# Sums of squares of the delta stage's queries and keys: high and low parts with rounded ones in place of one fp32 matmul

**Profiler page.** The page is one execution under the profiler, slowest core; times in us unless marked ns, Lnnn a source line. Parts: engine busy times, 40 slices in busy tenths (PEclk is TensorE's granted clock), DMA queues, the critical chain, the costliest instruction groups (busy, mean ns, idle before and its releaser), DMA issues.

```text
span 2396.0 us, 31921 instructions
## 1 busy us (share of the span) xinstructions
PE 2350.1 (98%) x12225; PEld 2010.3 (84%) x12225; DVE 1560.1 (65%) x2097; ACT 1124.0 (47%) x1516; POOL 34.9 (1%) x79
## 2 busy tenths in 40 slices
PE   8999999999999999999999999999999999999998
PEld 8999988778888888888889888887888888888886
DVE  6767785676666666755587657766766666666556
ACT  4446654454444444444465445546444444444443
POOL 1000000100000000000000000000000000000000
PEclk9999999999999999999999999999999999999999
DMA  7555442735555555655546643245555555565553
GB/s 266 183 186 190 163 141 88 286 138 193 193 193 193 193 193 193 228 193 193 193 161 225 214 161 106 88 158 177 176 199 194 193 191 195 194 218 203 193 193 111
DMA packets 180441, 440.08 MB, mean 184 GB/s; under 512 B 7304, under 2 KB 19728, under 8 KB 166016
## 3 DMA queue, kind: packets, MB, share of 16 engines
q1 hardware_dynamic: 177984, 425.75, 51.2%
q0 software_dynamic: 2368, 13.13, 1.4%
HBM read 436.74 MB, written 2.11 MB: 183 GB/s over the span
## 4 chain that ended last, share of the span: by engine, by line
PE 89%; DVE 6%; ACT 3%; issue 1%; DMA 1%; SPq 0%; DVEq 0%; ACTq 0%
PE bank L1909 28%; PE bank L1911 28%; PE bank L1910 28%; PE bank L2199 1%; DVE w_lo L1177 1%; PE bank L2423 1%; ACT w_hi L669 1%; PE bank L2396 1%; PE bank L2174 1%; DVE stats L1255 1%; DVE x L1254 1%; DVE spare_lo L1177 0%; PE bank L2414 0%; ACT yt L744 0%; DVE yt L1278 0%
## 5 line engine op out<-in xcount | busy, mean ns | idle before, releaser
L1177 DVE TENSOR_TENSOR w_lo<-raw,w_hi 128x1024 fp32r<-128x1024 f32 x774 | 941.5, 1224 | 715.1 <-ACT w_hi L669 712.0
L669 ACT ACTIVATE w_hi<-raw 128x1024 fp32r<-128x1024 f32 x774 | 817.1, 1059 | 1050.2 <-PE bank L1911 1036.9
L1909 PE MATMUL bank<-w_hi,xt_hi 128*128 128x512 f32 x1904 | 746.7, 392 | 3.2 <-DVE xt_lo L1286 1.2
L1911 PE MATMUL bank<-w_hi,xt_lo 128*128 128x512 f32 x1904 | 741.9, 390 | 0.0
L1910 PE MATMUL bank<-w_lo,xt_hi 128*128 128x512 f32 x1904 | 741.8, 390 | 0.0
L1909 PEld LDWEIGHTS bank<-w_hi,xt_hi 128*128 128x128 f32 x1904 | 358.0, 188 | 78.5 <-issue 3.3
L1911 PEld LDWEIGHTS bank<-w_hi,xt_lo 128*128 128x128 f32 x1904 | 357.9, 188 | 75.0
L1910 PEld LDWEIGHTS bank<-w_lo,xt_hi 128*128 128x128 f32 x1904 | 357.9, 188 | 72.5
L1909 PE MATMUL bank<-xt_hi,w_hi 128*128 128x256 f32 x912 | 262.7, 288 | 8.7 <-DVE w_lo L1177 8.7
L1909 PE MATMUL bank<-w_hi,a_hi 128*128 128x512 f32 x672 | 261.4, 389 | 0.0
L1910 PE MATMUL bank<-w_lo,a_hi 128*128 128x512 f32 x672 | 261.4, 389 | 0.0
(11 more groups left out here) (288 smaller groups left out, 1456.6 us busy)
## 6 DMA issues: line engine op xcount, KB each, us to landing
raw<-in_ffn_w_in_dram SPq DMA_DIRECT2D x176, 1024.0 KB, 4.8
raw<-in_ffn_w_out_dram SPq DMA_DIRECT2D x88, 1024.0 KB, 4.9
raw<-in_hy_w_in_dram SPq DMA_DIRECT2D x53, 1024.0 KB, 5.0
raw<-in_nsa_w_in_dram SPq DMA_DIRECT2D x41, 1024.0 KB, 5.1
raw<-in_hy_w_out_dram SPq DMA_DIRECT2D x16, 1024.0 KB, 5.2
raw<-in_nsa_w_out_dram SPq DMA_DIRECT2D x16, 1024.0 KB, 5.1
raw<-in_hy_w_in_dram SPq DMA_DIRECT2D x8, 512.0 KB, 8.0
raw<-in_cmp_w_k_dram SPq DMA_DIRECT2D x4, 1024.0 KB, 5.4
```

The lines of the kernel that those rows point to most:

```text
L669: act.activation(weights_of(h)[0], half_of(h), ACT.Copy).then_inc(w_hi_ready, 1)
L1177: dv.tensor_tensor(lo, src, hi.bitcast(F32), ALU.subtract).then_inc(w_lo_ready, 1)
L1909: pe.matmul(dst, l_hi, r_hi, start=start, stop=False, skip_group_check=shared)
L1911: return pe.matmul(dst, l_lo, r_hi, start=False, stop=stop, skip_group_check=shared)
```

**Old kernel.**

| what | value |
|---|---|
| median of 3 runs | 2398.44 us (2394.88 to 2401.35) |
| the profiled execution | 2397.81 us, span 2396.0 us |
| TensorE (PE) busy | 2350.1 us, 98% |
| VectorE (DVE) / ScalarE (ACT) busy | 1560.1 us, 65% / 1124.0 us, 47% |
| L2148 PE, ones by squares, 128x512 | x16 records for 8 matmuls, 592 ns each |
| L842 ACT, square of a unit | x8, 627 ns |
| L849 ACT, root of a unit | x8, 680 ns, and 4 table loads of 1283 ns |
| L1456, L1457 DVE, reciprocal and scaling of a unit | x8, 3346 ns and 691 ns |
| L669 ACT, high part of a half | x774, 1059 ns |
| L1177 DVE, low part of a half | x774, 1224 ns |
| PE's idle time between 175 and 300 us | 0.3 us, ended by DVE L1177 |

**Computes.**

```python
def l2norm(t):
    return t * lax.rsqrt(jnp.sum(jnp.square(t), axis=-1, keepdims=True) + NORM_EPS)
...
    qkv = jax.nn.silu(causal_depthwise_conv(dn_qkv, dn_conv_w))
    q, k, v = jnp.split(qkv, 3, axis=-1)
...
    q, k, v, z = l2norm(heads(q)), l2norm(heads(k)), heads(v), heads(dn_z)
```

**Change tried.** ScalarE squares each unit twice: once to fp32 (`norm_sq`) and once rounded to fp32r (`norm_hi`). VectorE subtracts the second from the first (`norm_lo`, fp32r). TensorE multiplies both by a rounded matrix of ones, summing in PSUM, and waits for the low part in place of the square. VectorE's subtractions stand at fixed places between its halves of weights: for the even unit of a chunk three halves ahead of its reciprocal, for the odd unit behind the even unit's scaling and one more half. The two new tiles lie inside `yt`.

```diff
--- before.py
+++ after.py
@@ -110,11 +110,13 @@
         a_lo = sb("a_lo", [P, 4, SEQ], F32R)
         big_at = place[0]
         big = sb("big", [P, 12288])
+        yt_at = place[0]
         yt = sb("yt", [P, KT, SEQ])
         gb_at = place[0]
         gb = sb("gb", [P, 2, D])
         ident = sb("ident", [P, P])
         ones = sb("ones", [P, P])
+        ones_r = sb("ones_r", [P, P], F32R)
         upper = sb("upper", [P, P])
         neg_lower = sb("neg_lower", [P, P])
         blk_mask = sb("blk_mask", [P, len(BLOCKS), P])
@@ -182,6 +184,8 @@
         conv_in = gb_flat[:, 0:2048].rearrange("p (a f t) -> p a f t", a=2, f=4)
         conv_out = gb_flat[:, 2048:3072].rearrange("p (f t) -> p f t", f=4)
         ba_out = yt[:, KT - 1, :]
+        norm_hi = sb("norm_hi", [P, 512], F32R, offset=yt_at + 4 * 2048)
+        norm_lo = sb("norm_lo", [P, 512], F32R, offset=yt_at + 4 * 2560)
         norm_sq, norm_q = (gb_flat[:, n:n + 512].rearrange("p (h d) -> p h d", h=4) for n in (3072, 3584))
         hT = big[:, 0:FT * SEQ].rearrange("p (f t) -> p f t", f=FT)
@@ -255,6 +259,7 @@
         gb_in, out_done = sem("gb_in"), sem("out_done")
         consts, pool_chain, x_scaled = sem("consts"), sem("pool_chain"), sem("x_scaled")
         dve, act_done = sem("dve"), sem("act_done")
+        square_lo_ready = sem("square_lo_ready")
         var_ready, std_ready, nmr_ready, x_normed = sem("var_ready"), sem("std_ready"), sem("nmr_ready"), sem("x_normed")
         xt_hi_ready, xt_lo_ready = sem("xt_hi_ready"), sem("xt_lo_ready")
         stage_free, silu_done = sem("stage_free"), sem("silu_done")
@@ -839,8 +844,9 @@
                 ins.then_inc(from_act, 1)
             def square(u):
-                act.activation(norm_sq, qkvT[:, 2 * u:2 * u + 2, :].rearrange("p f (a t) -> p (f a) t", a=2),
-                               ACT.Square).then_inc(act_done, 1)
+                v = qkvT[:, 2 * u:2 * u + 2, :].rearrange("p f t -> p (f t)")
+                act.activation(norm_sq.rearrange("p h d -> p (h d)"), v, ACT.Square)
+                act.activation(norm_hi[:, :], v, ACT.Square).then_inc(act_done, 1)
             def norm(u):
                 wait_sp(act, ("norm", u))
@@ -850,6 +856,7 @@
                                ACT.Sqrt, bias=eps_nm[:, :]).then_inc(sp_free[K[("norm", u)] % 4], 1)
             act.wait_ge(consts, 3)
+            act.activation(ones_r[:, :], ones[:, :], ACT.Copy)
             soft, expA = sm[:, 9, :], misc_w[:, 120:128]
             for j in range(2):
                 for n in range(3):
@@ -1456,11 +1463,21 @@
                 own(dv.reciprocal(r, r))
                 to_act(dv.scalar_tensor_tensor(v, r, SCALE if u < 4 else 1.0, v, ALU.mult, ALU.mult))
+            def square_lo(u):
+
+                dv.wait_ge(act_done, u + 1)
+                dv.tensor_tensor(norm_lo[:, :], norm_sq.rearrange("p h d -> p (h d)"), norm_hi[:, :].bitcast(F32), ALU.subtract)\
+                  .then_inc(square_lo_ready, 1)
+
             def halves_and_units(m, first=5):
-                halves(first)
+                halves(first - 3)
+                square_lo(2 * m - 2)
+                halves(3)
                 unit(2 * m - 2)
-                halves(3)
+                halves(1)
+                square_lo(2 * m - 1)
+                halves(2)
                 unit(2 * m - 1)
             for j in range(2):
@@ -2142,10 +2159,11 @@
             small(S["ba"], C["ba"])
             def squares_sum(u):
-                pe.wait_ge(act_done, u + 1)
+                pe.wait_ge(square_lo_ready, u + 1)
                 name = ("norm", u)
                 b = sp_use(name)
-                sp_done(pe.matmul(b[:, :], ones[:, :], norm_sq.rearrange("p h d -> p (h d)"), start=True, stop=True), name)
+                pe.matmul(b[:, :], ones_r[:, :], norm_hi[:, :], start=True, stop=False)
+                sp_done(pe.matmul(b[:, :], ones_r[:, :], norm_lo[:, :], start=False, stop=True), name)
             def decays():
```

**Forecast.** It took TensorE, running in program order with almost no idle time, to set the pace: about 15.5 us of waits for VectorE's low parts less 3.2 us saved made 12 us slower, 2410 us, range 2404 to 2415.

**Outcome.** Slower: a run takes 0.71% more time than it did.

| | kernel before | kernel after |
|---|---|---|
| median of 6 runs | 2398.58 us (2394.88 to 2401.35) | 2414.47 us (2410.90 to 2419.62) |
| ratio | | 1.0071, 95% interval 1.0061 to 1.0081 |
| span of the profiled execution | 2396.0 us | 2417.9 us |

The change made the kernel 15.9 us slower, or 0.7%. The profiled execution of the kernel after was its slowest run, so its trace holds more than the median does.

The account below looks back on a forecast made before the run.

Parts of the forecast that it names:

- The main cause: TensorE, idle only 0.3 us between 175 and 300 us, waits for VectorE's in-order subtractions: about 15.5 us together.
- The waits, one by one: At the eight sums, even then odd: chunk 1 0.6 and 2.9 us, chunk 2 3.7 and 1.6, chunk 4 0.5 and 2.9.
- Need and supply move together: Chunk 2's even sum: low part ready near 214.8 us against TensorE's need at 211.2, 3.7 us lost.
- The odd sums: Chunk 1's odd subtraction, behind reciprocal, scaling and a half of weights, is ready at 199.0 against 196.2: about 2.9 us lost.
- The saving: On TensorE, two rounded passes of about 0.46 us replace one 0.86 us fp32 sum: 0.4 us eight times, 3.2 us.
- The missing term: the granted clock: No clock term in the prediction; TensorE's loss is the waits' length, about 15.5 us, less 3.2 us saved.
- The total: Whole kernel: about 15.5 us of waits less 3.2 us saved, 12 us slower; 2410 us, chance of slower 0.84.
- The other side: Weight splits run far enough ahead to hide TensorE's waits, leaving only the saving: 2395 us; chance of faster 0.06.

**Why the prediction was wrong in its size and right in its cause.**

- **The main cause.** The prediction said that TensorE would stand and wait for the low parts, because VectorE makes them behind other work in its own order. That is what made the kernel slower. TensorE waited for the subtraction for 15.8 us over the eight sums. With the added work kept and that wait taken away (the second pass read the high part again) the kernel took 2395.97 us, 0.9982 (0.9972 to 0.9991) of the kernel before. With the fp32 matmul put back and the wait kept it took 2420.07 us.
- **The waits, one by one.** It forecast 0.6, 2.9, 3.7, 1.6, 0, 3.4, 0.5 and 2.9 us, together about 15.5; measured were 0.38, 2.75, 3.75, 2.53, 0, 3.25, 0.19 and 2.95, together 15.8. The one clear miss, 1.6 against 2.53 us, is the odd sum of chunk 2: VectorE's last half of weights ahead of the reciprocal came only at 224.70, since ScalarE's split of it had waited 2.63 us for TensorE to free the slot, and TensorE was late by the wait before it. The low clock has no part in this miss: with the waits filled by useless passes and the clock at 1.00 the same sum still came 2.5 us after its due start (at 228.72 us, the last pass of the projection before it having started at 226.06).
- **Need and supply move together.** For chunk 2 it set TensorE's need (211.2) and the low part (214.8) at their places in the trace before, without the 2.6 us or so that TensorE would by then be late. That did no harm: the half of weights ahead of that subtraction began at 216.60 in place of 213.02, so VectorE was late by the same 2.6 us beside the 1.0 us from before the stage. The splits follow TensorE's pace, so a wait in one chunk does not shorten the wait in the next: with the odd subtractions moved ahead, and the odd sum's wait in chunk 1 gone, this sum still waited 3.76 us.
- **The odd sums.** It put their waits down to the reciprocal and scaling (4.0 us) ahead of the subtraction. With only the odd subtractions moved ahead of that pair the kernel took 2401.11 us (the kernel before, beside it, 2399.36), and of the waits only that of 3.6 us in chunk 2 and one of 0.2 us were left in the profile.
- **The saving, sized too large.** It took 0.4 us for each of eight sums, 3.2 us. Without waits that is what there is: 0.46 us a sum in place of 0.86, and 3.4 us between the medians (2.2 to 6.7 by the interval). Behind a wait it is less. A sum that comes out of a wait holds TensorE for 0.58 us, one fell under the low clock and took 1.02, and the eight together saved 1.9 us, not 3.2.
- **The missing term: the granted clock.** This is the step that failed: the prediction priced a wait at its own length and put the clock at nothing. In the trace of the change the clock fell to half for about 3 us with three of the waits, in stretches with the passes at 0.21 us in place of 0.12; that cost about 4.3 us (3.9 in the gaps between sums and 0.4 in a sum). With the waits filled by useless passes the clock stayed at 1.00 there and the stage was 4.3 us shorter. The Trainium skill, in "TensorE: Matmul & The Clock Gate", section "HAM oscillation — how this bites in real kernels", tells of a kernel in which waits for DMA between groups of matmuls let the clock fall, so that each next group begins at half speed. For waits on VectorE this trace shows the like: 0.50 was granted from 0.6 us behind the end of the wait of 3.75 us, from 1.1 us behind that of 2.53, and from 0.4 us ahead of the end of that of 3.25, and not with the waits of 2.75 and 2.95 us.
- **The total.** It forecast 12 us more, 2410 us with a range to 2415. Measured were 15.9 us more by the medians (2414.47, just inside the range), and 14.6 to 19.4 by the interval of the ratio on 2398.58 us, so the whole interval lies above 12 us. Waits less the smaller saving give 13.9 us; what the median has beyond that is about 2 us. That it is the clock is likely, not shown for each run. The mean granted clock of the change's six runs was 0.997 at 2410.90 us, 0.996 at 2413.33, 0.995 at 2413.52, 2415.43 and 2415.79, and 0.994 at 2419.62. But that mean covers the whole execution, and the clock also falls outside this stage, in the kernel before too.
- **The other side.** The way to a faster kernel, with the weight splits so far ahead that VectorE reaches each subtraction early, did not happen. ScalarE's splits are held by the four slots: in the kernel after they waited for TensorE 22 times between 186 and 300 us, 38.4 us in all (38.3 in the kernel before), and VectorE, which works on what they leave, can't run ahead.

**What to carry to other kernels.**

When a step moves from one engine to two, look up where its new half stands in the second engine's program order and when the first engine will want it: here eight subtractions of 0.69 us turned a gain of 3.4 us into a loss of 15.9, and moving four of them ahead of a 3.35 us reciprocal brought back most of it. Price a wait of the engine that sets the pace at more than its length: add the slower start behind it and the chance that the clock falls. To tell a wait from the work that comes with it, keep all the work and let the consumer read something that is ready.

**What had not been expected of the hardware.**

- Waits of 2.53, 3.25 and 3.75 us came with about 3 us at half the granted clock, while waits of 2.75 and 2.95 us in the same execution came with none. With the fp32 matmul put back, three waits were 2.54 us long, and the clock fell with two of them. With the odd subtractions moved ahead, the wait of about 3.75 us came with 6.8 us at half clock in place of 3.4. The length of a wait alone doesn't tell whether the clock falls or for how long; what else decides it stays open.
- After the wait of 2.53 us the clock was still 1.00 when TensorE took up work at 231.70 and fell about 1 us later, during dense work.
- The two passes of a sum start 0.34 us apart when the first comes out of a wait, and 0.23 us apart when it does not. With the waits filled by useless passes it was still 0.34 us, though TensorE then stood idle for 0.2 us at most; why stays open.
- One instruction of 128x512 on an engine that is busy 65% of the time can still come 3 us late, because its place in the order counts and not the engine's share.
